# Prompt attention of a hybrid encoder step: scores in four column groups of 32, keys on partitions by block transposes on VectorE, one list of parts for every engine

## The chip, the cores and the metric

The kernel runs on one core of one Trainium2 chip. The metric is the device time of one execution in microseconds (us): the median of three runs of the kernel before is 3856.28 us (3854.42 to 3856.79). Engines are named as in the profile: PE is TensorE's matmuls, PEld its weight loads, DVE is VectorE, ACT is ScalarE, POOL is GpSimd, SP is SyncE.

## The reference

The reference is one step of a two-layer encoder (an even layer with a gated delta rule beside multi-head latent attention, an odd layer with a gated recurrence), for a prompt of 2048 tokens and a sample of 64. The change touches one piece: the attention of the prompt in the even layer. All arrays are float32. Cut to that:

```
scale = (D_NOPE + D_ROPE) ** -0.5          # 64 + 32 = 96
k_chunk = k_pos // CHUNK                   # CHUNK = 64
def block(qb, pb):                         # 128 queries of 8 heads
    s = einsum('bqhd,bkhd->bhqk', qb, k) * scale
    mask = k_chunk[None, :] <= (pb // CHUNK)[:, None]
    p = softmax(where(mask, s, -inf), axis=-1)
    return einsum('bhqk,bkhd->bqhd', p, v) # v: 64 wide
o_b = attention(q_b, k_b, v) * silu(z_b)
```

A query sees every key of its own chunk of 64 tokens and of all earlier chunks. The queries come from a latent of 384 columns: `q_b = rmsnorm(cq) @ w_uq`, with a rotation of the last 32 columns of each head.

## The kernel before

The work is written out by hand, engine by engine, with semaphores between the engines; no scheduler sets the order. The prompt is 16 tiles of 128 queries (`NT`); tile m sees m+1 tiles of 128 keys, so the work of a tile grows from 1 to 16 key tiles. `kT` holds the keys transposed, two halves of four heads with 96 rows (one half is named `shared` in the profile), `V` the values, both already in SBUF when `attention` begins. For each tile and each head:

- TensorE writes the scores of 128 queries to `sps`, in banks of 512 keys (L1542). A float32 matmul runs as two passes, so each stands twice in the profile.
- VectorE takes the row maxima of each bank out of PSUM (L1701); the last 64 columns of a tile's own block count for the later 64 queries alone, so they have an instruction of their own (L1703). A small reduction joins the maxima and negates them (L1706).
- ScalarE computes the exponentials with the maxima as bias and sums them as it goes (L1630, L1633); a zeroed corner of `Pr`, written once by GpSimd (L1490), stands for the keys that are not seen.
- TensorE transposes the weights, 128x128 at a time, into two PSUM banks (L1558), one for each head of a pair. ScalarE copies one bank out (L1644), VectorE the other (L1711).
- TensorE multiplies the values, the two heads of a pair side by side in two column groups of 64 (L1571); ScalarE copies the result out (L1666).

Four pairs make a tile. Beside them, once a tile: the queries of the next tile (transposes L1503, matmuls L1510, scaling L1616, rotation L1689 to L1693, transposes L1516, copies L1621), and for the last tile the reciprocal of the sums (L1716, L1718), the gate (L1721), its transposes (L1522) and the gated product (L1730), which SyncE stores. Scores are asked for one pair ahead of the transposes (`pair`), so VectorE and ScalarE work on the next pair while TensorE turns this one. Two PSUM banks outside the scores and one spare serve the once-a-tile steps.

Before the loop a stage of its own builds `kT` and `V` (`keys` in the listing); GpSimd's only work there is to start the load of `w_uq`.

## Time and profile before

| what | value |
|---|---|
| median of three runs | 3856.28 us |
| the profiled execution's own time | 3852.64 us |
| its span, first to last instruction | 3850.9 us |
| mean granted clock of TensorE | 0.975 |
| busy over the span: PE, PEld, DVE, ACT, POOL | 94%, 67%, 44%, 33%, 4% |
| first scores of the attention to the end of its last gated product | 1441 to 2088 us |

The profiled execution is 1.74 us longer than its span and 3.64 us shorter than the median of the runs. The busy shares are averages over stages that differ; the attention is a sixth of the span. A matmul's duration in the profile includes its way through the array, so matmuls overlap and durations don't add up to time; the distance between starts, or the busy time of a group divided by its count, tells the rate. "The granted clock" is the share of full speed (2.4 GHz) that TensorE was granted; the lower of its two levels is 1.2 GHz.

### The profile page before, as it was taken

The page shows a single profiled execution, that of the slowest core. Times are in us where ns is not written, and L with a number is a line of the kernel's source. Part 1 is how long each engine was busy: PE and PEld are TensorE (multiplying, and loading weights), DVE is VectorE, ACT ScalarE, POOL GpSimd, SP SyncE. Part 2 cuts the span into 40 slices and gives each one's busy share as a digit, 9 for nine tenths or more (in the row PEclk, how much of TensorE's full clock was granted, in tenths as well). Part 3 has the DMA queues.
Part 4 walks back from the last instruction along what each step waited for, and adds up shares of the span by engine and source line. Part 5 has one row for each costly group of instructions (what it writes and reads, how often), then busy time and mean ns, then how long its engine had stood idle before and what let it go on. Part 6 is the DMA issues. An engine that isn't in the chain of part 4 may idle for free. (4 is left out here: it accounts for less than half of the span.)

```text
span 3850.9 us, 64024 instructions
## 1 busy us (share of the span) xinstructions
PE 3632.5 (94%) x25552; PEld 2574.5 (67%) x25552; DVE 1711.8 (44%) x4404; ACT 1261.8 (33%) x3117; POOL 167.8 (4%) x193
## 2 busy tenths in 40 slices
PE   6999999978997979999999998999999999799998
PEld 3777777757886535666665445767767776677775
DVE  1443343445663235655554222122122112599996
ACT  1111111125663226655553011122122212355553
POOL 0000000011111000000000000000000000000100
PEclk8999999989998989999999999999999999899999
DMA  7111111143311020000003563111111111434333
GB/s 293 47 54 47 60 46 46 44 105 105 97 49 47 3 61 32 25 17 17 14 9 122 203 229 110 71 71 54 65 71 65 56 70 65 181 115 165 140 131 118
DMA packets 123795, 319.68 MB, mean 83 GB/s; under 512 B 39016, under 2 KB 57368, under 8 KB 118360
## 3 DMA queue, kind: packets, MB, share of 16 engines
q1 hardware_dynamic: 120840, 290.58, 20.9%
q0 software_dynamic: 2768, 26.47, 2.4%
q8 instruction: 134, 2.20, 0.2%
q14 instruction: 53, 0.43, 0.1%
HBM read 207.26 MB, written 109.74 MB: 82 GB/s over the span
## 5 line engine op out<-in xcount | busy, mean ns | idle before, releaser
L2378 PE MATMUL e_p<-e_hT,w_ahead 128*128 128x128 f32 x3264 | 411.1, 276 | 3.5 <-DMA shared<-w_in_o 3.5
L2378 PEld LDWEIGHTS e_p<-e_hT,w_ahead 128*128 128x128 f32 x3264 | 389.7, 193 | 11.5 <-issue 11.5
L535 PEld LDWEIGHTS a_p<-a_hT,w_even 128*128 128x128 f32 x3264 | 368.6, 193 | 9.4 <-issue 7.7
L535 PE MATMUL a_p<-a_hT,w_even 128*128 128x128 f32 x3264 | 368.8, 276 | 1.3 <-DVE a_hT L318 1.3
L550 PE MATMUL a_p<-w_even,a_hT 128*128 128x512 f32 (+2 forms) x1024 | 369.5, 521 | 0.0
L550 PEld LDWEIGHTS a_p<-w_even,a_hT 128*128 128x128 f32 x1024 | 193.7, 190 | 164.3 <-issue 115.2
L1701 DVE TENSOR_REDUCE q_mx<-q_sps 128x1 f32<-128x512 f32 (+4 forms) x320 | 181.5, 583 | 215.6 <-PE q_sps L1542 214.7
L2770 PE MATMUL h_b<-h_w,h_oT 128*128 128x512 f32 x512 | 236.6, 596 | 0.0
L2225 PE MATMUL c_b<-shared,c_oc 128*128 128x512 f32 x512 | 225.8, 601 | 10.8 <-DMA c_oc<-scr_ob 10.8
L2329 ACT ACTIVATE e_r<-e_p 128x512 f32<-128x512 f32 x66 | 39.4, 597 | 518.7 <-PE e_p L2384 299.0
L1630 ACT ACTIVATE q_P<-q_sps,q_mx 128x512 f32<-128x512 f32 (+4 forms) x320 | 190.6, 602 | 20.3 <-DVE q_mx L1706 15.5
L2425 DVE TENSOR_SCALAR e_fg<-e_sg,k_lb 128x128 f32<-128x128 f32 x136 | 36.4, 341 | 355.9 <-ACT e_sg L2329 355.9
L2225 PEld LDWEIGHTS c_b<-shared,c_oc 128*128 128x128 f32 x512 | 97.3, 192 | 138.0 <-issue 132.5
L2384 PE MATMUL e_p<-w_ahead,e_hT 128*128 128x512 f32 x384 | 170.0, 592 | 0.0
L1558 PE MATMUL q_t<-k_ident,q_P 128*128 128x128 f32 x1088 | 156.5, 278 | 10.6 <-ACT q_PT L1644 7.7
L2378 PE MATMUL e_p<-e_hT,shared 128*128 128x128 f32 x1088 | 166.4, 276 | 0.0
L574 DVE SCALAR_TENSOR_TENSOR a_cv<-a_xp,k_cw,a_cv 128x128 f32<-128x128 f32 x612 | 165.2, 346 | 1.8
L1558 PEld LDWEIGHTS q_t<-k_ident,q_P 128*128 128x128 f32 x1088 | 124.2, 141 | 56.8 <-issue 25.9
L1571 PE MATMUL q_o<-q_PT,V 128*64 128x128 f32 x2176 | 151.6, 280 | 7.5 <-DVE q_PT L1711 2.4
L2378 PEld LDWEIGHTS e_p<-e_hT,shared 128*128 128x128 f32 x1088 | 143.8, 193 | 0.0
L1571 PEld LDWEIGHTS q_o<-q_PT,V 128*64 128x64 f32 x2176 | 117.5, 137 | 38.7 <-issue 27.3
L1644 ACT COPY q_PT<-q_t 128x512 f32<-128x512 f32 (+3 forms) x160 | 83.3, 521 | 181.8 <-PE q_t L1558 181.1
(461 smaller groups left out, 5770.5 us busy)
## 6 DMA issues: line engine op xcount, KB each, us to landing
scr_qkg<-e_r SPq DMA_DIRECT2D x68, 512.0 KB, 2.6
h_rq<-scr_qkg SPq DMA_DIRECT2D x17, 2048.0 KB, 10.5
scr_iz<-e_r SPq DMA_DIRECT2D x34, 512.0 KB, 2.6
scr_qkv<-a_cv SPq DMA_DIRECT2D x17, 768.0 KB, 3.2
d_sc<-scr_qkv SPq DMA_DIRECT2D x17, 768.0 KB, 4.6
wa<-w_ada SPq DMA_DIRECT2D x8, 1536.0 KB, 16.4
w_ahead<-w_ada POOLq DMA_DIRECT2D x8, 1536.0 KB, 7.9
w_ahead<-w_in_o POOLq DMA_DIRECT2D x6, 2048.0 KB, 10.2
```

The source lines that it names most:

```text
L535: mm = pe.matmul(bank[g][:, (c % 4) * P:(c % 4 + 1) * P], w[:, k, c * P:(c + 1) * P], hT[:, p, k, :], start=k == 0, stop=k == KD - 1)
L550: mm = pe.matmul(dst[:, 0:b - a], hT[:, p, k, :], w[:, k, a:b], start=k == 0, stop=k == KD - 1)
L574: u = dve.scalar_tensor_tensor(out=cv[:, p, c, :], in0=xp[:, c, j:j + P], scalar=cw[:, j, c:c + 1], in1=cv[:, p, c, :], op0=ALU.mult, op1= ...
L1558: mm = pe.transpose(tps[p][:, i % 4 * P:(i % 4 + 1) * P], Pr[:, slot(z, 2 * j + p), i * P:(i + 1) * P], ident[:, :])
L1571: mm = pe.matmul(ops[p * DV:(p + 1) * DV, 0:P], V[0:rows, i, 2 * j + p, :], PT[0:rows, n, p, i % 4 * P:(i % 4 + 1) * P], start=i == 0, sto ...
L1630: a = act.activation(Pr[:, s, lo:hi - own], flat[:, at + lo:at + hi - own], ACT.Exp, bias=mx[:, p, 7:8], accum_out=ls[:, z.m % 2, h, b:b + 1])
L1644: act.copy(PT[:, z.turned(j, b) % 2, 0, 0:w], tps[0][:, 0:w]).then_inc(pt_a, 1)
L1701: u = dve.tensor_reduce(mx[:, p, 1 + b:2 + b], flat[:, at + lo:at + hi - own], AX, ALU.max)
L2225: mm = pe.matmul(bank[2 * p + j][:, :], oc[:, p, k, :], w[:, k, j * 512:(j + 1) * 512], start=k == 0, stop=k == KD - 1)
L2378: mm = pe.matmul(bank[n % 4][:, c * P:(c + 1) * P], w[k][:, a:a + P], hT[:, p, k, :], start=k == 0, stop=k == KD - 1)
L2384: mm = pe.matmul(bank[n % 4][:, :], hT[:, p, k, :], w[k][:, n * 512:(n + 1) * 512], start=k == 0, stop=k == KD - 1)
L2770: mm = pe.matmul(bank[4 + j][:, :], oT[:, p, k, :], w[:, k, j * 512:(j + 1) * 512], start=k == 0, stop=k == KD - 1)
```

## The change

The scores of a head are computed in another layout. The 128 queries are four groups of 32 (u); the 128 keys of a tile are four groups of 32 (i). A matmul has 32 queries as stationary columns and the keys of group i of every tile as moving columns, and writes to partitions 32i to 32i+31. So partition 32i+q holds query q of group u against the keys of group i, and the columns hold 32 keys for each tile. Sixteen matmuls make a head, four for each u. A 97th row of keys and queries carries the mask: a product of 1 and -1e30 for keys that are not seen; GpSimd writes these rows and clears them from tile to tile.

In this layout a transpose of 32x32 blocks, which VectorE has, puts the keys on the partitions in the order that `V` has: `STREAM_TRANSPOSE` goes from `Pr` to `PT` in SBUF. TensorE's transposes and the copies out of PSUM fall away. In exchange a query's maximum is spread over four partition groups: VectorE copies three groups' partial minima to the first (they are negated), reduces them, and copies the result back to the other three. The sums of the four groups are added by four small matmuls with `fold`.

Every engine runs over one list of parts: a part is a whole head up to 8 key tiles, and half a head (two of the four query groups) above. TensorE is up to three parts ahead (`SLOTS`), VectorE takes the maxima of part s+2, transposes part s, then gathers and spreads the maxima of part s+2. The once-a-tile steps share one PSUM bank, `aux`, and stand at fixed heads of a tile.

VectorE at the full size (16 key tiles) before, the gate of the last tile but one and one head behind it (`q_ls` and `q_l` are sums, `q_rc` their reciprocals, `q_G` the gate, `q_sps` scores, `q_mx` maxima, `q_t` the PSUM bank of transposes, `q_PT` the weights with keys on partitions):

```order
L1716 TENSOR_REDUCE q_l<-q_ls 128x8
L1718 RECIPROCAL q_rc<-q_l 128x8
L1721 TENSOR_TENSOR q_G<-q_zb,q_rc 128x512
L1701 TENSOR_REDUCE q_mx<-q_sps 128x1 x4
L1703 TENSOR_REDUCE q_mx<-q_sps 64x1
L1706 TENSOR_REDUCE q_mx<-q_mx 128x1
L1711 COPY q_PT<-q_t 128x512 x2
```

And the same place in the changed kernel, the gate and one part, which is half a head (`q_low` are the groups' minima, `q_top` the joined ones, `q_P` the weights in SBUF, `q_aux` the shared bank):

```order
L1723 RECIPROCAL q_rc<-q_aux 128x8
L1727 TENSOR_TENSOR q_G<-q_zb,q_rc 128x512
L1694 TENSOR_REDUCE q_low<-q_sps 128x2
L1717 STREAM_TRANSPOSE q_PT<-q_P 128x2x16x32
L1700 COPY q_low<-q_low 32x2 x3
L1704 TENSOR_REDUCE q_top<-q_low 32x2
L1707 COPY q_top<-q_top 32x2 x3
```

A pair of heads at this size had 16 instructions on VectorE and has 36 in its four parts; the copies out of PSUM became transposes within SBUF, and each part has seven small instructions that depend on one another in three steps.

TensorE at the full size before (`q_o` is the output bank, `q_qT` the queries):

```order
L1558 MATMUL q_t<-k_ident,q_P 128x128 x8
L1571 MATMUL q_o<-q_PT,V 64x128 x16
L1542 MATMUL q_sps<-kT,q_qT 128x512 x4
L1558 MATMUL q_t<-k_ident,q_P 128x128 x16
L1571 MATMUL q_o<-q_PT,V 64x128 x8
```

And in the changed kernel at the same size (`q_ls` are the sums, `q_fold` adds the four groups, `q_aux` is the shared bank):

```order
L1575 MATMUL q_o<-q_PT,V 64x128 x16
L1564 MATMUL q_sps<-shared,q_qT 32x512 x16
L1520 MATMUL q_aux<-q_ls,q_fold 32x8 x4
L1564 MATMUL q_sps<-shared,q_qT 32x512 x8
L1575 MATMUL q_o<-q_PT,V 64x128 x16
```

The transposes (L1558) are gone; the scores of a part are eight matmuls of 32 stationary columns where a head had four of 128, and the values of a pair follow three and four parts after its scores.

The diff, cut to what the text speaks of:

```diff
+            for half in kT:
+                hidden = half[HQ:HQ + 1, :, :].rearrange("p h (t c) -> p h t c", c=P)
+                pool.memset(hidden[:, :, :, 0:CH], 0.0)
+                pool.memset(hidden[:, :, :, CH:P], UNSEEN)
...
+        Pr = sb(f"{tag}_P", [P, 2, PARTS, 512])
+        PT = sb(f"{tag}_PT", [P, 4, NT, P])
+        low = sb(f"{tag}_low", [P, HELD, PARTS, PARTS])
+        top = sb(f"{tag}_top", [P, HELD, PARTS])
+        ls = sb(f"{tag}_ls", [P, 2, PARTS, HB])
+        fold, rc = sb(f"{tag}_fold", [P, B]), sb(f"{tag}_rc", [P, HB])
         G = sb(f"{tag}_G", [P, HB * DV])
         oU = sb(f"{tag}_oU", [P, 2, PAIRS, P])
...
+        sps = ps(f"{tag}_sps", [P, 2 * SLOTS, 512])
+        aux, ops = ps(f"{tag}_aux"), ps(f"{tag}_o")
...
+                self.kt = m + 1
+                self.n = B * self.kt
+                self.wide = 128 if self.kt <= 4 else 256 if self.kt <= 8 else 512
+                self.own = 4 if self.kt <= 8 else 2
+                self.parts = PARTS // self.own
+                self.s0 = prev.s0 + HB * prev.parts if prev else 0
...
+            pool.memset(qT[HQ:HQ + 1, :, :, 0:CH], 1.0)
+            pool.memset(qT[HQ:HQ + 1, :, :, CH:P], 0.0).then_inc(ones, 1)
+            def unmask(m, half):
+                pool.wait_ge(sc_r, sizes[m].exps(4 * half + 3))
+                pool.memset(kT[half][HQ:HQ + 1, :, m * P + CH:(m + 1) * P], 0.0).then_inc(seen, 1)
...
+            def scores(z, h, part):
+                if part == 0:
+                    pe.wait_ge(qT_out, 2 * z.m + 1 + h // 4)
+                    if h == 0:
+                        since(pe, seen, 2 * z.m - 1)
+                        pe.wait_ge(ones, 1)
+                    if h == 4:
+                        since(pe, seen, 2 * z.m)
+                keys = kT[h // 4][0:HQ + 1, h % 4, :].rearrange("p (t c) -> p t c", c=P)[:, 0:z.kt, :]
+                since(pe, exp_r, z.slot(h, part) - SLOTS + 1)
+                to = z.scores_of(h, part)
+                for u in range(z.own):
+                    at = (part * z.own + u) * B
+                    for i in range(4):
+                        mm = pe.matmul(to[i * B:(i + 1) * B, u, :].rearrange("p (t c) -> p t c", c=B), qT[0:HQ + 1, z.m % 2, h, at:at + B],
+                                       keys[:, :, i * B:(i + 1) * B], start=True, stop=True)
+                mm.then_inc(sc_r, 1)
...
+            def products(z, j, n, of):
+                if n == 0:
+                    pe.wait_ge(pt_r, no(z, 2 * j) + 2)
+                    since(pe, oU_r, z.m * PAIRS + j)
+                mm = None
+                for c in range(z.kt * n // of, z.kt * (n + 1) // of):
...
+            for s in range(len(parts_in_order) + 4):
+                if s in begins:
+                    between(*begins[s])
+                if s < len(parts_in_order):
+                    scores(*parts_in_order[s])
+                for n, back in enumerate((3, 4)):
+                    if s - back in turned_by:
+                        products(*turned_by[s - back], n, 2)
...
+            def exps(z, h, part):
+                n, s = no(z, h), z.slot(h, part)
+                act.wait_ge(top_r, s + 1)
+                since(act, pt_r, n - 1)
+                if h == 0 and part == 0:
+                    since(act, folded, z.m - 1)
+                of = z.scores_of(h, part)
+                for u in range(z.own):
+                    at = part * z.own + u
+                    a = act.activation(Pr[:, n % 2, at, 0:z.n], of[:, u, :], ACT.Exp, bias=top[:, s % HELD, u:u + 1],
+                                       accum_out=ls[:, z.m % 2, at, h:h + 1])
                 a.then_inc(exp_r, 1)
...
+            def maxima(z, h, part):
+                s = z.slot(h, part)
+                dve.wait_ge(sc_r, s + 1)
+                dve.tensor_reduce(low[:, s % HELD, 0, 0:z.own], z.scores_of(h, part), AX, ALU.max, negate=True).then_inc(part_r, 1)
+
+            def lowest(z, h, part):
+                s = z.slot(h, part)
+                dve.wait_ge(part_r, s + 1)
+                for i in range(1, 4):
+                    u = dve.tensor_copy(low[0:B, s % HELD, i, 0:z.own], low[i * B:(i + 1) * B, s % HELD, 0, 0:z.own])
+                u.then_inc(gathered, 1)
+                dve.wait_ge(gathered, s + 1)
+                since(dve, exp_r, s - HELD + 1)
+                dve.tensor_reduce(top[0:B, s % HELD, 0:z.own], low[0:B, s % HELD, :, 0:z.own].rearrange("p i u -> p u i"), AX, ALU.min).then_inc(low_r, 1)
+                dve.wait_ge(low_r, s + 1)
+                for i in range(1, 4):
+                    u = dve.tensor_copy(top[i * B:(i + 1) * B, s % HELD, 0:z.own], top[0:B, s % HELD, 0:z.own])
+                u.then_inc(top_r, 1)
+
+            def turned(z, h, part):
+                n = no(z, h)
+                if part == 0:
+                    since(dve, pv_r, n // 2 - 1)
+                to = PT[:, n % 4, 0:z.kt, :].rearrange("p t (u q) -> p u t q", q=B)
+                dve.wait_ge(exp_r, z.slot(h, part) + 1)
+                own = slice(part * z.own, (part + 1) * z.own)
+                u = dve.transpose(to[:, own], Pr[:, n % 2, own, 0:z.n].rearrange("p u (t k) -> p u t k", k=B))
+                if part == z.parts - 1:
+                    u.then_inc(pt_r, 1)
+
...
+            for s, (z, h, part) in enumerate(parts_in_order):
+                following = parts_in_order[s + 2] if s + 2 < len(parts_in_order) else None
+                m, begun = begins.get(s + 2, (0, None))
+                if begun == 3 and m:
+                    gates(m - 1)
+                if begun == 5 and after(sizes[m]):
+                    rotate(m + 1)
+                if following:
+                    maxima(*following)
+                if begun == 5 and m:
+                    gated(m - 1)
+                turned(z, h, part)
+                if following:
+                    lowest(*following)
...
```

## Rows read from the trace of the kernel before

**Rows 1.** Windows: stretch, length, busy us by engine, granted clock, DMA share, GB/s

```profile
1441.00:1452.00 11.00, 9.80 (x35) 6.15 (x35) 3.22 (x16) 5.27 (x22) 0.00 (x0) 0.69 0.00 0
1452.00:1500.00 48.00, 41.31 (x242) 26.62 (x243) 28.01 (x95) 32.22 (x117) 0.00 (x0) 0.93 0.10 32
1500.00:1703.00 203.00, 196.26 (x1356) 130.67 (x1356) 121.95 (x304) 130.44 (x415) 0.00 (x0) 1.00 0.07 23
1703.00:2088.00 385.00, 374.73 (x2687) 245.85 (x2683) 219.06 (x447) 215.69 (x642) 0.00 (x0) 1.00 0.07 24
```

**Rows 2.** Waits in 1426 to 2090: us in total, times, longest

```profile
DVE q_mx L1701 <- PE q_sps L1542: 214.7, 217, 5.8
```

**Rows 3.** Groups by form, attention stage, TensorE: count, busy us, mean ns

```profile
L1558 PE MATMUL q_t<-k_ident,q_P 128*128 128x128 f32 x1088 | 156.5, 278 | 10.6 <-ACT q_PT L1644 7.7 <-ACT q_qT L1621 1.5
L1571 PE MATMUL q_o<-q_PT,V 128*64 128x128 f32 x2176 | 151.6, 280 | 7.5 <-DVE q_PT L1711 2.4 <-issue 2.4 <-ACT q_PT L1644 0.7
...
L1542 PE MATMUL q_sps<-shared,q_qT 96*128 96x512 f32 x224 | 107.7, 606 | 1.8 <-ACT q_P L1630 1.1 <-ACT q_P L1633 0.7
...
L1510 PE MATMUL q_t<-q_wu,q_cqT 128*128 128x384 f32 x96 | 38.5, 541 | 0.6 <-ACT q_cqT L1611 0.6
L1510 PE MATMUL q_sps<-q_wu,q_cqT 128*128 128x384 f32 x96 | 33.7, 487 | 0.0
...
L1522 PE MATMUL q_t<-k_ident,q_G 128*128 128x128 f32 x64 | 10.5, 287 | 0.0
```

**Rows 4.** The same view: VectorE groups that the change removes or keeps

```profile
L1701 DVE TENSOR_REDUCE q_mx<-q_sps 128x1 f32<-128x512 f32 x192 | 132.8, 692 | 178.3 <-PE q_sps L1542 177.7
...
L1721 DVE TENSOR_TENSOR q_G<-q_zb,q_rc 128x512 f32<-128x512 f32 x16 | 11.1, 692 | 0.7 <-DVE q_rc L1718 0.2
...
L1701 DVE TENSOR_REDUCE q_mx<-q_sps 128x1 f32<-128x64 f32 x32 | 6.9, 217 | 11.6 <-PE q_sps L1542 11.4
...
L1718 DVE RECIPROCAL q_rc<-q_l 128x8 f32<-128x8 f32 x16 | 3.3, 203 | 0.5
```

**Rows 5.** The same view: ScalarE, GpSimd

```profile
L1630 ACT ACTIVATE q_P<-q_sps,q_mx 128x512 f32<-128x512 f32 x192 | 131.2, 687 | 10.4 <-DVE q_mx L1706 6.5
...
L1630 ACT ACTIVATION_READ_ACCUMULATOR q_P<-q_sps,q_mx 128x1 f32 x320 | 64.4, 201 | 0.0
...
L1630 ACT ACTIVATE q_P<-q_sps,q_mx 128x64 f32<-128x64 f32 x32 | 10.1, 316 | 2.7 <-DVE q_mx L1706 2.4
...
L1490 POOL MEMSET q_P<- 64x1024 f32 x4 | 3.6, 951 | 47.6 <-POOLq L95 47.6
```

**Rows 6.** Timeline of VectorE, a chunk's row maxima: start us, us

```profile
1441.50 0.22 DVE L1701 TENSOR_REDUCE q_mx<-q_sps 128x1 f32<-128x64 f32 x1 [2.82 <-PE q_sps L1542]
1441.74 0.23 DVE L1703 TENSOR_REDUCE q_mx<-q_sps 64x1 f32<-64x64 f32 x1
1442.00 0.15 DVE L1706 TENSOR_REDUCE q_mx<-q_mx 128x1 f32<-128x2 f32 x1
```

**Rows 7.** Timeline of VectorE near the start: two small instructions

```profile
43.72 0.17 DVE L166 COPY k_mB<-md 128x8 f32<-128x8 f32 x1
43.79 0.16 DVE L167 TENSOR_TENSOR k_gg<-md,k_cols 128x8 f32<-128x8 f32 x1
```

**Rows 8.** Groups by form, whole span: VectorE from SBUF to SBUF

```profile
L2875 DVE TENSOR_TENSOR h_qe<-h_rq,h_EG 128x1024 f32<-128x1024 f32 x17 | 20.7, 1218 | 0.0
...
L2421 DVE COPY e_hTr<-e_hT 128x1024 f32<-128x1024 f32 x17 | 11.7, 687 | 9.6 <-PE e_p L2384 9.6
...
L2883 DVE COPY h_ED<-h_EG 128x8 f32<-128x8 f32 x1 | 0.2, 155 | 0.0
```

**Rows 9.** Timeline of TensorE in the delta rule: two column groups of 64

```profile
942.78 0.27 PE L997 MATMUL d_b<-d_S,d_wT 128*64 128x128 f32 x1
942.78 0.27 PE L998 MATMUL d_b<-d_S,d_qe 128*64 128x128 f32 x1
942.89 0.27 PE L997 MATMUL d_b<-d_S,d_wT 128*64 128x128 f32 x1
```

More of the change, by code:

```diff
@@ new lines, in scores_of @@
+            def scores_of(self, h, part):
+                at = self.at(h, part)
+                return flat[:, at:at + self.own * self.wide].rearrange("p (u k) -> p u k", u=self.own)[:, :, 0:self.n]
+        sizes = []
+        for m in tiles:
+            sizes.append(Size(m, sizes[-1] if sizes else None))
+        heads_in_order = [(z, h) for z in sizes for h in range(HB)]
+        parts_in_order = [(z, h, part) for z, h in heads_in_order for part in range(z.parts)]
+        begins = {z.slot(h, 0): (z.m, h) for z, h in heads_in_order}
@@ L1452, in _ @@
+        turned_by = {z.slot(2 * j + 1, z.parts - 1): (z, j) for z in sizes for j in range(PAIRS)}
+        after = lambda z: sizes[z.m + 1] if z.m + 1 < len(sizes) else None
+        no = lambda z, h: z.m * HB + h
         @block.sync
@@ L1483, in _ @@
             store(len(tiles) - 1)
-            for p in range(min(2, len(tiles))):
+            for p in range(2):
                 sp.wait_ge(stored[p], (len(tiles) + 1 - p) // 2 * 16)
@@ L1597, in _, with between @@
-            latents(0)
-            queries(0)
-            queries_T(0)
-            scores(sizes[0], 0)
-            scores(sizes[0], 1)
-            for z in sizes:
-                for j in range(PAIRS):
-                    pair(z, j)
+            def between(m, h):
+                if h == 1 and after(sizes[m]):
+                    latents(m + 1)
+                if h == 2 and after(sizes[m]):
+                    queries(m + 1, 1)
+                if h == 3 and m:
+                    sums(m - 1)
+                if h == 4 and after(sizes[m]):
+                    queries(m + 1, 0)
+                if h == 5 and m:
+                    gates_T(m - 1)
+                if h == 6 and after(sizes[m]):
+                    queries_T(m + 1, 0)
+                if h == 7 and after(sizes[m]):
+                    queries_T(m + 1, 1)
```

340 lines of the change are left out of this document (109 added, 231 removed).

## The prediction

> **What bounds the kernel now.** I read the windows first: from the first scores to the end of the last gated product, 647 us, TensorE's matmuls are busy for 86 to 97% of each stretch, and VectorE and ScalarE for 29 to 67% [rows 1]. The waits agree: VectorE waits 214.7 us for scores in the stage [rows 2]. So TensorE bounds the attention, at nearly every size of tile. The groups say with what [rows 3]: transposes 156.5 us, values 151.6 us, scores of full banks 107.7 us in one half of the heads (the other half reads alike), queries 38.5 + 33.7 us, and four small groups of at most 10.5 us. Outside the attention nothing changes that the next stage waits for but the moment of its start, so the change of the stage is the change of the kernel.
>
> **TensorE after.** The transposes go (156.5 us). The scores keep their columns if four column groups run side by side: a head has 16 matmuls of 32 stationary columns in two passes, 8 rounds of four, each with 32 columns per key tile. The trace has two groups of 64 columns side by side: the matmuls of two groups start within the same hundredth of a microsecond, and the next of the same group 0.11 us later for 128 columns [rows 9], which is 0.86 ns a column. So a round costs 0.0275 us per key tile, and a head 0.22 us per key tile: 3.5 us at 16 key tiles, about what it costs today (8 passes of 107.7/224 = 0.48 us, 3.8 us [rows 3]). Four groups at once the trace does not show: the bounds are four side by side, or two by two (twice the time, 8 x 136 x 0.22 = 239 us more; 136 is the sum of key tiles over the 16 tiles). I take four, as the pair shows no loss. Values stay: 151.6/1088 = 0.14 us per key tile and head. The once-a-tile work is at most 72.2 + 4 x 10.5 = 114 us, 0.9 us a head (128 heads). With 0.3 us a head for the changes between groups of 32 and of 64 columns (an allowance of mine, about two matmuls' lengths of 0.27 us beyond their 0.11 us step [rows 9]), a head costs TensorE 1.2 + 0.36 us per key tile (1.6, 4.1 and 7.0 us at 1, 8 and 16), over all 8 x (16 x 1.2 + 0.36 x 136) = 545 us.
>
> **VectorE after**, term by term. There are 192 parts (64 of whole heads, 128 of halves) and 8 x 128 x 136 = 139,264 columns to go through.
> - Maxima: 512 columns take 692 ns and 64 take 217 ns [rows 4], so 1.06 ns a column and 0.149 us an instruction: 147.6 + 28.6 = 176 us.
> - Block transposes, which no row shows. The nearest are a float32 copy from SBUF to SBUF, 687 ns for 1024 columns, and a two-operand instruction, 1218 ns; a copy of 8 columns takes 155 ns [rows 8]. By these a column costs 0.52 or 1.05 ns: 101 or 174 us in all. Half that pace, 2.1 ns, would be 320 us. I take 174: the maxima and the two-operand instruction share that pace, and only the plain copy has the other. (The Trainium skill, "Vector Engine (DVE) Microarchitecture Reference", § The reshape front-end and per-opcode configuration, says a transpose sustains one element per cycle per lane. No row here shows it; by that page the estimate is 174 as well, and the gain of a copy's pace is out.)
> - Gathering and spreading: six copies and a reduction a part, about 155 ns each [rows 6, 8]. How close they follow one another decides. Small instructions on the same partitions start 0.07 us apart though each lasts 0.17 [rows 7]. But where the second reads from another partition (L1703 from row 64, after L1701 from row 0), it starts only 0.02 us after the first has ended, and an instruction that waits for the one before starts 0.03 us after its end [rows 6]. All six copies change the partition they read or write. So 7 x 0.155 + 4 x 0.02 + 3 x 0.03 = 1.255 us a part, 241 us. Overlapped it would be 0.745 us, 143 us. I take 241. (The Trainium skill, "VectorE: DVE Perf Modes", § Two Vector instructions with no wait between them, states this as a rule: an instruction whose input or output starts in another group of 32 partitions than the last starts when every earlier one has finished. The trace agrees: 0.02 us after the end in rows 6 against 0.07 us from start to start in rows 7. By the rule 241, without it 143.)
> - The transposes may begin before the maxima end, by some 0.09 us [rows 7], or not: -17 to 0, taken -9.
> - What stays: queries' rotation, reciprocal, gate and gated product, seven groups of 3.3 to 11.1 us [rows 4], 48 us.
>
> Sum: 176 + 174 - 9 + 241 + 48 = 630 us. A head costs 2.1 us at 1 key tile, 4.0 at 8, and 5.8 and 7.7 at 9 and 16, where two parts pay the fixed cost twice. So VectorE is above TensorE at 1 key tile (2.1 against 1.6), level at 8 (4.0 against 4.1), and above from 9 on (7.7 against 7.0 at 16). It becomes the bound.
>
> **ScalarE** has four exponentials a head: at most 4 x (687 + 201) ns = 3.6 us at 16 key tiles and 4 x (316 + 201) = 2.1 us at 1 [rows 5]; overlapped it is less. Its copies of transposed weights go. It hides behind VectorE but for the smallest tiles, where it is near. GpSimd: the zeroed corner (3.6 us [rows 5]) goes from the stage; four clears of 4096 elements on one partition come into the stage ahead, some 4 x 3.8 us by the rate of 951 ns for 1024, behind a DMA issue and beside TensorE's work there. If that cover were gone, 15 us would show. The small clears from tile to tile have the half of a tile to run in. SyncE's list is the same.
>
> **Around the loop.** At the start the queries share one bank: +1 us. At the end the last pair's values follow the last transposes: 2 x 16 x 0.14 = 4.5 us, and the reciprocal and gate wait behind them: 5 us in all. Waits added: the gather waits for the maxima, and behind it on VectorE stand the next maxima, for which ScalarE waits two parts later, so its depth hides them. For the parts of 1 to 8 key tiles, where TensorE and VectorE are within 10 to 30% and the once-a-tile steps come in lumps (half of the queries is 72.2/32 = 2.3 us at once, as long as a head), I add a third of a microsecond for each of 64 parts, 20 us; from none to 0.9.
>
> Sum for the stage: 630 + 1 + 5 + 20 = 656 us against 647 in the trace. With 2 us off for the end's gate work counted in both, +7 us on the profiled execution's 3852.64 us: 3860 us. That execution is 3.6 us under the median of the runs, which I leave out, as it is within what I can resolve. A change of under 0.2% (7.7 us) is not told from none here.
>
> **Rivals.**
> - *VectorE is cheaper than I count.* Copies that overlap (-98) or transposes at a copy's pace (-73) put VectorE at 532 to 557 us, below TensorE's 545 at most sizes. The bound goes back to TensorE with its own dead times: about 545 + 25 + 25 for sizes where VectorE is still above, 595 against 647, so 3800 us. For it: the rows of small instructions [rows 7]. Against: rows 6.
> - *Slower: the small tiles stall on TensorE's clock.* In the first window TensorE was busy 89% and had 0.69 of the clock, in the second 86% and 0.93 [rows 1]. TensorE is fed by VectorE now and idles in every head. If 1 to 8 key tiles run at 0.7, their TensorE work, 8 x (8 x 1.2 + 0.36 x 36) = 180 us, becomes 257, against VectorE's 200: +57, 3910 us. It decides from a granted clock of 0.9 (180/0.9 = 200). Against: the later windows hold 1.00, and a late TensorE is a busy one.
> - *Column groups run two by two, or transposes at half pace*: +239 on TensorE (784 against 545) or +146 on VectorE. Either ends near 4000 us. Nothing in the trace speaks for it.
>
> **Chances.** VectorE bound as counted 0.62 (its own range 3835 to 3890), cheaper 0.15, small tiles 0.15, near 4000 0.08. The first case splits to a third faster (0.20), three tenths level (0.19), the rest slower (0.23), because its stalls, its overlap and its price each carry 15 us or more. Faster: 0.20 + 0.15 = 0.35; within 0.2%: 0.19; slower: 0.23 + 0.15 + 0.08 = 0.46. The range of 8 in 10 is 3800 to 3915: it leaves out half of the cheap case and the case near 4000.
>
> **What will show it.** Right: VectorE busy over 90% from 9 key tiles on and waiting little; the copies about 0.17 us apart; a transpose of 1024 columns near 1.2 us; TensorE's scores of a half head near 1.8 us. A transpose near 0.7 or copies 0.07 us apart: the cheap case. A granted clock under 0.9 between 1450 and 1640 us, or VectorE waiting for scores there: the slow one. A half head's scores taking 3.5 us or more: groups in pairs. If VectorE still waits for TensorE at 16 key tiles, the step that names the bound was wrong.

## The result and the profile after

The changed kernel takes 3884.36 us (median of four runs, 3880.36 to 3887.67) against 3856.53 us before (four runs, 3854.42 to 3859.79): the ratio is 1.0071, 95% interval 1.0054 to 1.0088. It is slower by 27.8 us. The forecast was 3860 us, with a range of 3800 to 3915.

| what | before | after |
|---|---|---|
| the profiled execution's own time | 3852.64 us | 3880.36 us |
| its span | 3850.9 us | 3878.6 us |
| mean granted clock of TensorE | 0.975 | 0.963 |
| attention's first queries asked for | 1426.38 us | 1429.48 us |
| first scores | 1440.98 us | 1444.47 us |
| end of the last gated product | 2087.7 us | 2117.6 us |

From first scores to the last gated product the stage takes 673.1 us, where the forecast had 656 and the kernel before 646.7. The two profiled executions stand 27.7 us apart: 3.1 us were lost before the stage began, 26.8 us in it, and 2.2 us came back behind it. Of the 3.1, some 2.9 arise in the sample's attention, which the change doesn't touch: it begins 0.3 us earlier than before and ends 2.6 us later. Its start had the lower granted clock after (TensorE's PEclk is the third figure from the end). The first row is of before, the second of after:

```profile
1231.00:1261.00 30.00, 23.09 (x177) 18.18 (x178) 8.35 (x17) 7.64 (x16) 6.95 (x6) 0.85 0.20 66
```

```profile
1231.00:1261.00 30.00, 23.94 (x171) 19.71 (x172) 7.75 (x16) 7.65 (x16) 6.95 (x6) 0.73 0.20 66
```

The windows of the stage after, as [rows 1]: the start, the tiles of few keys, the rest of the tiles of up to 8 key tiles, and from the first maxima over 9 key tiles to the end of the last transposes.

```profile
1445.00:1452.00 7.00, 5.34 (x105) 3.30 (x105) 3.55 (x19) 2.70 (x16) 0.00 (x0) 0.76 0.01 2
1452.00:1500.00 48.00, 35.08 (x645) 22.14 (x632) 37.65 (x169) 25.44 (x150) 1.54 (x5) 0.86 0.06 19
1500.00:1660.50 160.50, 138.45 (x2096) 90.17 (x2099) 142.79 (x441) 89.36 (x411) 3.37 (x11) 0.95 0.09 30
1660.50:2108.40 447.90, 360.89 (x3873) 181.12 (x3866) 407.97 (x1206) 183.20 (x588) 4.29 (x14) 0.93 0.07 23
```

VectorE (third busy figure) is busy 91% of the last window and TensorE (first) 81%; before it was 97% for TensorE in [rows 1]. The bound has changed hands. TensorE's granted clock, 1.00 from 1500 us on before, is 0.95 and 0.93 in the last two windows. VectorE's waits over the whole stage, where [rows 2] had 214.7 us:

```profile
DVE q_low L1694 <- PE q_sps L1564: 30.6, 30, 3.6
DVE q_rt L1685 <- ACT q_qb L1624: 11.3, 1, 11.3
DVE q_PT L1717 <- ACT q_P L1639: 7.6, 15, 1.0
```

And in the last window alone:

```profile
DVE q_low L1694 <- PE q_sps L1564: 16.3, 14, 3.6
```

VectorE's groups after, which answer to [rows 4] and to the terms of the forecast's sum (count, busy us, mean ns of one, idle time before them):

```profile
L1717 DVE STREAM_TRANSPOSE q_PT<-q_P 128x640 f32<-128x640 f32 (+11 forms) x192 | 177.5, 924 | 7.8 <-ACT q_P L1639 7.6
L1694 DVE TENSOR_REDUCE q_low<-q_sps 128x2 f32<-128x576 f32 (+15 forms) x192 | 175.2, 912 | 35.3 <-PE q_sps L1564 30.6
L1707 DVE COPY q_top<-q_top 32x2 f32<-32x2 f32 (+1 forms) x576 | 92.6, 161 | 12.0
L1700 DVE COPY q_low<-q_low 32x2 f32<-32x2 f32 (+1 forms) x576 | 91.8, 159 | 10.2
L1704 DVE TENSOR_REDUCE q_top<-q_low 32x2 f32<-32x8 f32 (+1 forms) x192 | 30.5, 159 | 6.7
```

The joining of the maxima costs 92.6 + 91.8 + 30.5 us busy and 12.0 + 10.2 + 6.7 us between its instructions: 243.8 us, more than the maxima or the transposes themselves. One part at 15 and 16 key tiles on VectorE, and three parts' scores on TensorE beside it:

```profile
2040.02 0.50 DVE L1700 COPY q_low<-q_low 32x2 f32<-32x2 f32 x3
2040.55 0.16 DVE L1704 TENSOR_REDUCE q_top<-q_low 32x2 f32<-32x8 f32 x1
2040.74 0.50 DVE L1707 COPY q_top<-q_top 32x2 f32<-32x2 f32 x3
2041.38 1.16 DVE L1694 TENSOR_REDUCE q_low<-q_sps 128x2 f32<-128x960 f32 x1
2042.46 1.17 DVE L1717 STREAM_TRANSPOSE q_PT<-q_P 128x960 f32<-128x960 f32 x1
...
2043.14 5.37 PE L1564 MATMUL q_sps<-shared,q_qT 97*32 97x512 f32 x48
```

Three copies in 0.50 us at 0.16 each start 0.17 us apart, so they follow one another without overlap. The transposes start 0.08 us before the maxima end. On TensorE 48 matmuls take 5.37 us, so the 16 of a half head take 1.79.

### The profile page after: what moved, and what is told of

It reads as the page before. It is cut to its first block and busy times, and to the rows that moved or that the text cites. A ratio compares the mean times of both kernels' runs of the same rounds, so it can differ in the third digit from the quotient of the medians.

```text
span 3878.6 us, 70294 instructions
## 1 busy us (share of the span) xinstructions
PE 3559.7 (92%) x28048; PEld 2471.8 (64%) x28048; DVE 1933.8 (50%) x5379; ACT 1179.1 (30%) x3085; POOL 189.0 (5%) x225
## 5 line engine op out<-in xcount | busy, mean ns | idle before, releaser
L1639 ACT ACTIVATE q_P<-q_sps,q_top 128x32 f32<-128x32 f32 (+15 forms) x512 | 243.4, 495 | 134.8 <-DVE q_top L1707 134.6
L1575 PE MATMUL q_o<-q_PT,V 128*64 128x128 f32 x2176 | 166.0, 303 | 62.8 <-DVE q_PT L1717 62.5
L1575 PEld LDWEIGHTS q_o<-q_PT,V 128*64 128x64 f32 x2176 | 133.3, 151 | 126.2 <-DVE q_PT L1717 88.1
L1694 DVE TENSOR_REDUCE q_low<-q_sps 128x2 f32<-128x576 f32 (+15 forms) x192 | 175.2, 912 | 35.3 <-PE q_sps L1564 30.6
L1717 DVE STREAM_TRANSPOSE q_PT<-q_P 128x640 f32<-128x640 f32 (+11 forms) x192 | 177.5, 924 | 7.8 <-ACT q_P L1639 7.6
L1564 PE MATMUL q_sps<-kT,q_qT 97*32 97x32 f32 (+15 forms) x2048 | 147.7, 423 | 20.8 <-ACT q_P L1639 20.7
L1564 PE MATMUL q_sps<-shared,q_qT 97*32 97x32 f32 (+15 forms) x2048 | 141.9, 412 | 12.0 <-ACT q_P L1639 11.7
L572 DVE TENSOR_SCALAR a_cv<-a_xp,k_cw 128x128 f32<-128x128 f32 x204 | 42.7, 295 | 204.7 <-ACT a_xp L484 204.7
```

The costliest lines, as they stand in the source:

```text
L1564: mm = pe.matmul(to[i * B:(i + 1) * B, u, :].rearrange("p (t c) -> p t c", c=B), qT[0:HQ + 1, z.m % 2, h, at:at + B], keys[:, :, i * B:(i ...
L1575: mm = pe.matmul(ops[p * DV:(p + 1) * DV, 0:P], V[:, c, 2 * j + p, :], PT[:, (2 * j + p) % 4, c, :], start=c == 0, stop=c == z.kt - 1)
L1639: a = act.activation(Pr[:, n % 2, at, 0:z.n], of[:, u, :], ACT.Exp, bias=top[:, s % HELD, u:u + 1], accum_out=ls[:, z.m % 2, at, h:h + 1])
L1694: dve.tensor_reduce(low[:, s % HELD, 0, 0:z.own], z.scores_of(h, part), AX, ALU.max, negate=True).then_inc(part_r, 1)
L1717: u = dve.transpose(to[:, own], Pr[:, n % 2, own, 0:z.n].rearrange("p u (t k) -> p u t k", k=B))
```

## The experiments

For every kernel the table has its time, the ratio to the kernel before with its interval, and three lengths from its trace: from the first row maxima to the first over 9 key tiles (small), from there to the end of the last transposes (large), and from there to the end of the last gated product (tail).

| kernel | us | ratio, 95% interval | small | large | tail |
|---|---|---|---|---|---|
| after | 3884.4 | 1.0071, 1.0054 to 1.0088 | 215.5 | 447.8 | 9.3 |
| e1_no_join | 3772.1 | 0.9781, 0.9766 to 0.9796 | 195.0 | 358.1 | 7.9 |
| e2_one_group | 3812.8 | 0.9881, 0.9866 to 0.9897 | 209.4 | 383.1 | 7.7 |
| e3_join_head | 3858.4 | 1.0001, 0.9992 to 1.0010 | 224.4 | 415.3 | 8.7 |
| e4_two_banks | 3886.8 | 1.0073, 1.0060 to 1.0087 | 218.5 | 445.6 | 8.4 |
| e5_tree | 3856.2 | 1.0000, 0.9991 to 1.0009 | 218.9 | 420.5 | 9.0 |
| e6_tree_head | 3830.0 | 0.9925, 0.9911 to 0.9938 | 218.8 | 396.8 | 8.8 |
| e7_filler | 3885.6 | 1.0071, 1.0057 to 1.0085 | 223.0 | 444.5 | 8.4 |
| e8_gated | 3823.6 | 0.9904, 0.9889 to 0.9919 | 207.0 | 398.5 | 9.0 |
| e9_lag | 3818.5 | 0.9901, 0.9886 to 0.9916 | 201.9 | 400.4 | 8.8 |
| e10_all | 3808.5 | 0.9869, 0.9854 to 0.9884 | 194.1 | 397.3 | 9.2 |
| e11_four | 3780.7 | 0.9802, 0.9788 to 0.9815 | 195.2 | 368.8 | 7.7 |
| e12_pieces | 3783.4 | 0.9803, 0.9790 to 0.9817 | 195.2 | 369.9 | 6.4 |

Two limits of this table: the kernel before was timed anew beside each group of runs, with medians of 3856.5 to 3859.8 us, so times from different groups compare to some 3 us. And each length comes from one profiled execution: the small tiles run the same instructions in e3 as in after, and took 224.4 us against 215.5.

### The joining of the maxima: e1, e2

```diff
-                dve.tensor_reduce(low[:, s % HELD, 0, 0:z.own], z.scores_of(h, part), AX, ALU.max, negate=True).then_inc(part_r, 1)
+                since(dve, exp_r, s - HELD + 1)
+                dve.tensor_reduce(top[:, s % HELD, 0:z.own], z.scores_of(h, part), AX, ALU.max, negate=True).then_inc(top_r, 1)
...
             def lowest(z, h, part):
+                return
```

> Left out: the joining of the four groups' maxima (six copies and a reduction a part); each partition uses its own group's maximum as bias, so the weights of the four groups don't fit together and only the time is read. Theory 1 (VectorE bounds the large tiles, and the 241 us of small copies are on its path): VectorE's work in the stage falls from 630 to 390 us, TensorE becomes the bound from 9 key tiles on; those tiles fall from 414 us to about 365 to 390, the smaller ones by some 10 us, the kernel to 3825 to 3855 us, ratio to before 0.992 to 0.9995. Theory 2 (TensorE still bounds, held by its granted clock of 0.91 to 0.95 there): at most 10 us less than 3884, ratio 1.0045 or more, and VectorE just waits longer.

The time fell by 112 us to 3772, more than either theory said. The large tiles lost 90 us and the small ones 20; VectorE now waits for TensorE. One line of its waits, and the window of the large tiles:

```profile
DVE q_top L1695 <- PE q_sps L1564: 169.9, 122, 4.5
```

```profile
1639.90:1998.00 358.10, 333.78 (x3889) 166.43 (x3889) 261.57 (x311) 177.81 (x593) 4.30 (x14) 1.00 0.08 28
```

TensorE is busy 93% there at a granted clock of 1.00. So theory 1 stands: the joining was on the path, and the clock of 0.93 of after was what a TensorE that waits for VectorE gets, not the reason that it waits for it. How much of the 90 us came back by way of the clock, this run doesn't separate. My price was too small in good part because I had set the large tiles at 414 us (from the spacing of the gates); from the first maxima they take 447.8.

The second run leaves the count of instructions and changes where the copies read and write (its row maxima go to `top`, and its reduction to `aside`):

```diff
-                    u = dve.tensor_copy(low[0:B, s % HELD, i, 0:z.own], low[i * B:(i + 1) * B, s % HELD, 0, 0:z.own])
+                    u = dve.tensor_copy(low[0:B, s % HELD, i, 0:z.own], top[0:B, s % HELD, 0:z.own])
...
-                    u = dve.tensor_copy(top[i * B:(i + 1) * B, s % HELD, 0:z.own], top[0:B, s % HELD, 0:z.own])
+                    u = dve.tensor_copy(aside[0:B, i, 0:z.own], aside[0:B, 0, 0:z.own])
```

> Same count of copies and reductions, but all copies read and write partitions 0 to 31, so nothing is joined (each partition's own group's maximum is the bias; only the time is read). Theory 1 (an instruction that changes its partition group waits for the end of the one before): the three copies start 0.07 us apart where they were 0.17, a part's joining falls from 1.26 to about 0.9 us, VectorE's work by 70 us, and the kernel by 20 to 45 us, to 3840 to 3864, ratio 0.996 to 1.002. Rival (small copies never overlap more than they do, whatever their partitions): starts stay 0.17 apart and the time at 3884, ratio 1.007.

```profile
1991.78 0.25 DVE L1702 COPY q_low<-q_top 32x2 f32<-32x2 f32 x3
1992.06 0.15 DVE L1705 TENSOR_REDUCE q_aside<-q_low 32x2 f32<-32x8 f32 x1
1992.25 0.29 DVE L1708 COPY q_aside<-q_aside 32x2 f32<-32x2 f32 x3
```

Three copies take 0.25 and 0.29 us where they took 0.50, so within one partition group they overlap (each lasts about 0.15 us, so they start 0.05 and 0.07 us apart), and the part's joining takes 0.76 us instead of 1.22 (rows of after above). That is an estimated 0.46 x 192 = 88 us of VectorE, and 71.5 us show in the time. The forecast's choice between 241 and 143 us for the joining is decided for 241: the change of partition group costs some 0.1 us a copy. (By the rule of the Trainium skill, "VectorE: DVE Perf Modes", § Two Vector instructions with no wait between them, an instruction whose input or output starts in another group of 32 partitions starts when all earlier ones have finished; the trace agrees in both kernels.)

### Fewer joinings and shorter ones: e3, e5, e6

One joining a head above 8 key tiles:

```diff
-                dve.tensor_reduce(low[:, s % HELD, 0, 0:z.own], z.scores_of(h, part), AX, ALU.max, negate=True).then_inc(part_r, 1)
+                u = dve.tensor_reduce(low[:, no(z, h) % HELD, 0, part * z.own:(part + 1) * z.own], z.scores_of(h, part), AX, ALU.max, negate=True)
+                if part == z.parts - 1:
+                    u.then_inc(part_r, 1)
...
+                if following and following[2] == 1:
+                    lowest(*following[:2])
                 turned(z, h, part)
-                if following:
-                    lowest(*following)
+                if following and following[0].parts == 1:
+                    lowest(*following[:2])
```

> One joining a head above 8 key tiles, where there were two (each over two query groups), and it stands ahead of the second half's transposes; nothing is left out. Theory 1: VectorE's work falls by 64 x 1.26 = 80 us, a head at 16 key tiles from 7.7 to about 6.5 us, below TensorE's 7.0; the tiles of 9 to 16 fall by 20 to 45 us, the kernel to 3840 to 3865, ratio 0.996 to 1.002. Rival (the loop of scores, second maxima, joining, two exponentials has no slack: the first half's exponentials wait for the second half's maxima): no gain, or up to 15 us slower, with ScalarE waiting for the joining and TensorE for ScalarE.

It came to 3858.4 us, as theory 1 said: the large tiles lost 32 us, while the small ones, which the edit doesn't touch, took 9 us more. The tree:

```diff
-                for i in range(1, 4):
-                    u = dve.tensor_copy(low[0:B, s % HELD, i, 0:z.own], low[i * B:(i + 1) * B, s % HELD, 0, 0:z.own])
+                dve.tensor_copy(low[0:2 * B, s % HELD, 1, 0:z.own], low[2 * B:P, s % HELD, 0, 0:z.own]).then_inc(halved, 1)
+                dve.wait_ge(halved, s + 1)
+                dve.tensor_copy(low[0:B, s % HELD, 2:4, 0:z.own], low[B:2 * B, s % HELD, 0:2, 0:z.own]).then_inc(gathered, 1)
...
+                dve.tensor_copy(top[B:2 * B, s % HELD, 0:z.own], top[0:B, s % HELD, 0:z.own]).then_inc(doubled, 1)
+                dve.wait_ge(doubled, s + 1)
+                dve.tensor_copy(top[2 * B:P, s % HELD, 0:z.own], top[0:2 * B, s % HELD, 0:z.own]).then_inc(top_r, 1)
```

> The joining as a tree, nothing left out: one copy of 64 partitions and one of 32 gather, one of 32 and one of 64 spread, so four copies a part instead of six, each waiting for the one before. Theory 1 (each small instruction takes its full 0.16 to 0.2 us on VectorE's path, since the copies don't overlap anyway, so that a dependent copy costs no more than an independent one): a part's joining falls from 1.27 to about 0.97 us, VectorE's work by 58 us, and the kernel by most of it, 40 to 60 us as in the run with the copies in one group: 3824 to 3844 us, ratio 0.9915 to 0.997. Rival (the waits between dependent copies cost what the two copies save): 3884, ratio 1.005 to 1.009.

```profile
1952.27 0.17 DVE L1700 COPY q_low<-q_low 64x2 f32<-64x2 f32 x1
1952.47 0.16 DVE L1702 COPY q_low<-q_low 32x4 f32<-32x4 f32 x1
1952.66 0.15 DVE L1705 TENSOR_REDUCE q_top<-q_low 32x2 f32<-32x8 f32 x1
1952.85 0.16 DVE L1707 COPY q_top<-q_top 32x2 f32<-32x2 f32 x1
1953.04 0.16 DVE L1709 COPY q_top<-q_top 64x2 f32<-64x2 f32 x1
```

Each step takes 0.19 to 0.20 us from start to start, five of them 0.93: a copy that waits for the one before costs 0.02 us more than one that only changes the partition group. But of VectorE's 58 us only 28 showed in the time, where 40 to 60 had been expected: the large tiles lost 27 us and the small ones nothing (218.9 against 215.5). So in the small tiles VectorE's work was not what set the pace, which theory 1 as I had written it did not say. Both together:

> The tree and one joining a head together, nothing left out. Theory 1: against the run with one joining a head alone (3858 us) VectorE loses another 128 x 0.3 = 38 us; the large tiles are then near TensorE's own pace and take less of it, so 15 to 35 us come back: 3823 to 3843 us, ratio 0.991 to 0.996. Rival (the large tiles are held by the loop scores, maxima, joining, exponentials and not by VectorE's work): no more than the 0.3 us a head of the loop in the 64 heads of those tiles, 3845 or more, no better than the tree alone.

3830.0 us, 27 us below the kernel before, as expected; again all of it in the large tiles (396.8).

### What holds the small tiles: e4, e7, e8, e9, e10

First the shared bank. A bank of the scores that parts of up to 4 key tiles leave free takes the latents and the queries of tiles 0 to 4:

```diff
+        free = sps[:, 1, :]
+        bank = lambda m: free if m <= 4 else aux
...
-                    mm = pe.matmul(aux[:, 0:384], cqT[:, k, :], wu[:, k, half * 384:(half + 1) * 384], start=k == 0, stop=k == 2)
+                    mm = pe.matmul(bank(m)[:, 0:384], cqT[:, k, :], wu[:, k, half * 384:(half + 1) * 384], start=k == 0, stop=k == 2)
```

> The latents and queries of tiles 0 to 4 go to a bank of the scores that parts of up to 4 key tiles leave free, so the once-a-tile steps of the small tiles are two chains on two banks instead of one on one; nothing is left out. Theory 1 (tiles of 2 to 5 key tiles are held by the chain of once-a-tile steps on the one shared bank, 23 to 27 us a tile against 19 to 23 before): 5 to 15 us less, 3869 to 3879, ratio 1.003 to 1.006. Rival (they are held by TensorE's granted clock of 0.85 there, or by VectorE's order): within 4 us of 3884.

No gain, where 5 to 15 us had been expected. What waits for the gated product is the turning of the queries (L1539 in after), which stayed on the old bank: between 1452 and 1550 us TensorE waited for it as long as before. After, then e4:

```profile
PE q_aux L1539 <- DVE q_obT L1735: 8.9, 3, 3.1
```

```profile
PE q_aux L1544 <- DVE q_obT L1740: 9.2, 3, 3.2
```

Then the clock, the forecast's slower rival:

```diff
+            def filler(n):
+                for _ in range(n):
+                    pe.matmul(sps[:, 5, :], ident[:, :], V[:, 0, :, :], start=True, stop=True)
...
                     scores(*parts_in_order[s])
+                    if s < 4 * HB - 3:
+                        filler(1)
...
```

> Matmuls whose result nobody reads (into a bank that the small parts leave free) fill TensorE's idle time at the stage's start (9 of them, 128x128 by 512 columns) and follow each head's scores in the tiles of 1 to 4 key tiles (29 of them); nothing is left out. Theory 2 (the small tiles lose their time to TensorE's granted clock, 0.84 to 0.90 between 1441 and 1550 us against 1.00 in most of before): the granted clock rises to 0.95 or more in these stretches, and the first five tiles take 3 to 10 us less in spite of the added work, 3874 to 3881 us. Theory 1 (they are held by VectorE's and ScalarE's small instructions, which run at their own pace): the clock may rise, the tiles don't get shorter, and the fillers cost up to 10 us: 3884 to 3896.

```profile
1441.00:1452.00 11.00, 10.79 (x127) 5.26 (x125) 4.37 (x21) 3.56 (x13) 0.00 (x0) 1.00 0.09 22
1452.00:1500.00 48.00, 44.53 (x692) 23.13 (x692) 36.06 (x165) 26.31 (x155) 1.56 (x5) 1.00 0.06 18
```

The granted clock is 1.00 in both windows, 2.4 GHz, where after had 0.84 and 0.86 (the second is in the windows of after above):

```profile
1441.00:1452.00 11.00, 6.99 (x145) 4.43 (x145) 4.80 (x23) 3.85 (x18) 0.00 (x0) 0.84 0.08 22
```

The small tiles took 223.0 us, not less. The fillers added 23 us to TensorE's busy time (202.4 against 178.9 us in the small tiles), so this run doesn't tell what a full clock without them would give. One hint: e3, whose small parts are those of after, took 224.4 us with a clock of 0.64 between 1452 and 1500 us and 0.86 over all its small tiles, where after had 0.86 and 0.92 and took 215.5. That is 9 us; the 57 us of the rival were for a clock of 0.7 over all of them, which no run had.

Then the order of the once-a-tile steps, on the version e6. Around 1505 us of its trace:

```profile
1504.91 0.43 DVE L1687 TENSOR_TENSOR q_rt<-q_qb,q_cs 128x256 f32<-128x256 f32 x1
...
1506.12 0.55 DVE L1696 TENSOR_REDUCE q_low<-q_sps 128x4 f32<-128x384 f32 x1
1506.59 0.68 DVE L1740 TENSOR_TENSOR q_obT<-q_aux,q_oU 128x512 f32<-128x512 f32 x1
...
1507.41 0.61 PE L1541 MATMUL q_aux<-k_ident,q_qb 128*96 128x128 f32 x4 [2.60 <-DVE q_obT L1740]
...
1508.07 0.58 ACT L1630 COPY q_qT<-q_aux 96x512 f32<-96x512 f32 x1 [3.56 <-PE q_aux L1541]
```

VectorE does the rotation, a row of maxima and the gated product (L1740) one after the other; TensorE waits 2.60 us for the last, ScalarE 3.56 us for TensorE, and the exponentials of the next head, whose maxima were joined at 1504.88, stand behind ScalarE's copy. Two edits take this apart. The gated product one part earlier:

```diff
-                if begun == 5 and m:
+                if begun == 5 and sizes[m].parts == 2:
                     gated(m - 1)
...
                 turned(z, h, part)
+                if begun == 4 and m and sizes[m].parts == 1:
+                    gated(m - 1)
```

> On the version with the tree and one joining a head (3830 us): in the tiles of up to 8 key tiles VectorE's gated product stands one part earlier, behind the transposes and ahead of the joining; nothing is left out. Theory 1 for the small tiles (VectorE does the rotation, a row of maxima and the gated product one after the other, TensorE's turning of the queries waits up to 2.8 us for the last of them because all share one bank, and ScalarE's exponentials stand behind the copy of the turned queries): each of some 7 tiles gets 1 to 2 us shorter, 3816 to 3825 us. Rival (these waits are slack, the small tiles are held by the depth of the list of parts): within 4 us of 3830.

And ScalarE's copies one part later:

```diff
-                for n in (1, 2) if s == 0 else (s + 2,):
-                    if n in begins:
-                        between(*begins[n])
+                if s + 1 in begins:
+                    between(*begins[s + 1])
```

> On the same version: ScalarE does its once-a-tile copies (latents, queries, turned queries) one part later in its list, so that the exponentials of one more part go ahead of them; nothing is left out. Theory 1b (ScalarE waits up to 6 us in its list for TensorE's queries while exponentials behind them are ready, and TensorE's next scores wait for those exponentials): the waits for the shared bank shrink, 1 to 1.8 us for each of 4 steps in 15 tiles as far as they are on the path; estimated 15 to 50 us, 3780 to 3815 us. Rival (ScalarE's waits are slack, or TensorE only waits for the copies instead): within 8 us of 3830, or slower.

> Both edits together. If both theories hold, the sum of both gains; if one wait hides behind the other, no more than the larger: 3770 to 3815 us.

The first gave 6.4 us (small tiles 218.8 to 207.0), within its estimate, the second 11.5 us (201.9), a little less than its lower end of 15; both together 21.5 us (194.1), a little more than their sum of 17.9. Neither moved the large tiles, so there ScalarE's waits were slack, and the second theory was half wrong. ScalarE's two longest waits for the shared bank between 1441 and 1700 us, e6 and then e9:

```profile
ACT q_qb L1626 <- PE q_aux L1531: 57.9, 18, 6.0
ACT q_qT L1630 <- PE q_aux L1541: 50.1, 19, 5.3
```

```profile
ACT q_qb L1626 <- PE q_aux L1531: 18.2, 15, 3.2
ACT q_qT L1630 <- PE q_aux L1541: 16.4, 14, 2.2
```

At 194.1 us the small tiles are as short as without any joining (195.0).

### The large tiles after that: e11, e12

```diff
-                for n, back in enumerate((3, 4)):
+                for n, back in enumerate((3, 4, 5, 6)):
                     if s - back in turned_by:
-                        products(*turned_by[s - back], n, 2)
+                        z, j = turned_by[s - back]
+                        if n < 2 * z.parts:
+                            products(z, j, n, 2 * z.parts)
...
```

> On the version with all edits so far (3809 us): above 8 key tiles the values of a pair come in four pieces, one behind each part's scores, instead of two of about 2 us; ScalarE copies their result two parts later. Nothing is left out. Theory (from 9 key tiles on the waits that are left, of 1.1 to 2.9 us each, end with scores that stand on TensorE behind a lump of values or of queries): about half of some 35 waits lose 1 us, 10 to 20 us in all, 3789 to 3799 us. Rival (TensorE's own work bounds these tiles, the order of its pieces doesn't matter): within 5 us of 3809.

3780.7 us: 27.8 us less (25.8 by the ratios to the kernel before), more than expected, all in the large tiles. The lumps were not the whole of it. TensorE's waits for transposed weights and VectorE's for scores between 1441 and 2040 us, e10 and then e11 (with ScalarE's wait for queries):

```profile
PE q_o L1577 <- DVE q_PT L1721: 56.6, 37, 4.5
...
DVE q_low L1695 <- PE q_sps L1566: 87.6, 73, 3.7
```

```profile
PE q_o L1577 <- DVE q_PT L1724: 17.3, 27, 3.7
...
DVE q_low L1698 <- PE q_sps L1566: 59.2, 77, 3.8
...
ACT q_qb L1628 <- PE q_aux L1531: 16.8, 15, 3.2
```

In two pieces, TensorE came early to the first half of a pair's values and waited for its last transposes with the next scores queued behind. In four, the first piece keeps its place in the list, but pieces of the pair before stand between the scores ahead of it, so TensorE comes to it later. (This reading is from the order of the list.) That wait lost 39 us and VectorE's wait for scores 28, which is what the time lost.

```diff
-                    queries(m + 1, 1)
+                    queries(m + 1, 1, 0, 384 // sizes[m].parts)
...
+                    if part and h in (2, 4) and after(z):
+                        queries(z.m + 1, int(h == 2), 192, 384)
```

> As the run with four pieces, and above 8 key tiles the queries of a half (6 matmul passes of 384 columns, 2.2 us) come as two pieces of 192 columns, each ahead of one part's scores. Theory: the 16 waits behind queries, about 2 us each, lose up to 1 us each, 5 to 15 us less than the run with four pieces. Rival (ScalarE, which copies only when the second piece is done, waits as much longer, or the six more weight loads a half cost it): within 5 us of that run, or slower.

3783.4 us, no gain over e11, where 5 to 15 us had been expected: ScalarE waits for the second piece instead, 43.4 us where it was 16.8.

```profile
ACT q_qb L1632 <- PE q_aux L1531: 43.4, 26, 3.2
```

The best version is e11: the change with the tree, one joining a head, the gated product earlier, ScalarE's copies later and the values in four pieces. It beats the kernel before by 2.0% (interval 1.85 to 2.12%).

## Why the prediction was right and where it was short

The mechanism was as forecast: VectorE takes the bound from TensorE, and the joining of the maxima is what it pays with. At 16 key tiles VectorE waited for scores only twice, 0.92 us in all. That the change would come out slower was no firm forecast (0.46 for slower, 0.35 for faster). The sum was 17 us short (656 against 673.1 us for the stage): the waits of the large tiles and the end lie above it, and VectorE's own work, 9 us under it, hides part of that.

| term of the sum, us | forecast | measured |
|---|---|---|
| maxima | 176 | 175.2 |
| block transposes | 174 | 177.5 |
| joining | 241 | 243.8 |
| overlap of maxima and transposes | -9 | about -20 |
| kept | 48 | 48.1 |
| VectorE's own work | 630 | about 621 |
| VectorE's waits in the loop | 20 | about 42 |
| start and end | 6 | 9.8 |

VectorE's own work is the busy time of the last four windows above, 592.0 us, and the 28.9 us between the instructions of the joining; the overlap is what the groups above and the kept ones exceed the busy time by, less 2.8 us that lie outside these windows. The loop lasts 215.5 + 447.8 us; what is left of it, 42 us, are waits: 21.6 us named in the small tiles (below), 16.5 in the large ones, and some 4 us of short gaps.

- **TensorE's 545 us.** In e1 TensorE is busy 509 us of a loop of 195.0 + 358.1 = 553 us, 93% of the large tiles. Four column groups do run side by side: 16 matmuls in 1.79 us are four rounds of 0.45 us for 512 columns, 0.87 ns a column against 0.86 in [rows 9]. The rival at 4000 us is out.
- **Transposes.** A mean of 924 ns where 174 us for 192 parts had said 906, and 1235 ns for 1024 columns (the mean of 24) where the two-operand instruction of [rows 8] had said 1218: right, and the cheap case with it out.
- **Joining.** Right to 1%, on the reading of [rows 6]; e2 is the run that decides it. The rival's 0.745 us a part leaves out the three gaps of 0.03 us that the 1.255 us contain; with them it would be 0.835 us, 160 us in all.
- **Overlap.** 0.08 us at a part's start as read from [rows 7], but a little more in sum than the 17 us that I had set as its end.
- **Small tiles.** The 20 us for 64 parts, put there as an allowance, were 22: 14.3 us for scores and 7.3 us for exponentials. That the sizes agree so well is luck: an allowance from none to 0.9 us a part could have met anything up to 58. Their cause, the once-a-tile steps, was named rightly, their place only by half: it is ScalarE's list, of which I wrote that it hides, and the gated product in VectorE's. Its work did hide (352 us of exponentials in a loop of 663); its waits in the list, 120.0 us for queries and 64.0 us for turned queries over the stage, did not.
- **Large tiles.** Here the sum was short. I let VectorE, as the bound, run without a wait from 9 key tiles on, beside a TensorE at full clock. It waited 16.3 us for scores [second fence of waits], 14 times, and TensorE's granted clock was 0.93. Twelve of the 14 waits, 15.7 us, stand behind stretches in which TensorE ran slowly (a granted clock of 0.50 to 0.68; 0.50 is the lower level, 1.2 GHz) after it had waited 1.7 to 2.6 us for transposed weights. The longest wait, and the same 24 matmuls of values one pair later, behind which VectorE did not wait for scores:

```profile
1866.03 2.83 PE L1575 MATMUL q_o<-q_PT,V 128*64 128x128 f32 x24 [2.16 <-DVE q_PT L1717]
1878.71 1.02 DVE L1694 TENSOR_REDUCE q_low<-q_sps 128x2 f32<-128x832 f32 x1 [3.62 <-PE q_sps L1564]
1883.99 1.53 PE L1575 MATMUL q_o<-q_PT,V 128*64 128x128 f32 x24 [1.90 <-DVE q_PT L1717]
```

```profile
1866.00:1874.50 8.50, 8.47 (x65) 5.48 (x65) 6.74 (x22) 1.29 (x4) 0.00 (x0) 0.50 0.00 0
1884.00:1891.00 7.00, 7.00 (x78) 4.42 (x82) 6.64 (x20) 1.38 (x5) 0.31 (x1) 1.00 0.22 70
```

TensorE works its list in order, so what is late in the values is late in the queries' six matmuls (2.2 us) and the scores behind them. The other two waits, at a full clock, are 0.21 and 0.37 us. This is read from the trace: no run holds the clock up in the large tiles and leaves the rest. In e11 the same list as in e10, in another order, took 28 us out of the large tiles; there TensorE's waits for transposed weights fell from 56.6 to 17.3 us.
- **The end.** 4.5 us of values were forecast at TensorE's usual step; the last pair's 64 matmuls took 6.58 us. TensorE had idled 4.63 us before, and the granted clock over them was 0.55:

```profile
2108.40 6.58 PE L1575 MATMUL q_o<-q_PT,V 128*64 128x128 f32 x64 [4.63 <-DVE q_PT L1717]
```

```profile
2108.40:2115.00 6.60, 6.60 (x72) 6.43 (x72) 0.00 (x0) 0.00 (x0) 0.00 (x0) 0.55 0.00 0
```

- **GpSimd's clears.** Hidden but for at most about 0.5 us: the sample's attention ended 2.57 us later than before, the stage with the clears 3.10 us.
- **The slow rival.** It named a price for a clock of 0.7 in the tiles of up to 8 key tiles, and 0.9 as the clock from which it would decide. After had 0.86 between 1452 and 1500 us and 0.95 from there to 1660.5, and VectorE's waits there were about the allowance. (The rival's 3910 us adds its 57 us to the kernel before; on the forecast's 3860 they would make 3917.) Against it I wrote that the later windows hold 1.00. They held 0.93, and it is there and at the end that the lower clock stands before the waits: 15.7 us, and 6.58 us of values where 4.5 were forecast.

## What to carry to other kernels

Count the small instructions of a join one by one where they change the partition group or wait for each other, not by their bytes: 192 joins of seven instructions cost more than all row maxima, and a third fewer joins of five instructions each was worth 54 us. When an engine becomes the bound by a few per cent, look next at the lists that the others work off in order: moving a gated product, four copies and a block of values by a part or two was worth another 49 us here.

## What the runs showed of the hardware

- A copy of a few columns on VectorE costs 0.17 us from start to start if it reads or writes another group of 32 partitions than the one before (after), and 0.05 to 0.07 us if not (e2); one that waits by a semaphore for the one before costs 0.19 to 0.20 us (e5). So a tree of four dependent copies and a reduction (0.93 us) was cheaper here than six copies across groups and a reduction (1.22 us).
- VectorE's transposes of 32x32 blocks in float32 go at 1235 ns for 1024 columns, the pace of its row maxima out of PSUM (1224 ns).
- TensorE's granted clock rose to 1.00 between 1441 and 1500 us with 38 matmuls that nobody reads, and the time stayed; without the joining it rose to 1.00 in the large tiles by itself. So a low clock in a stretch where TensorE waits for others is first an effect. It can cost time all the same: the last pair's values took 6.58 us at a clock of 0.55, on the way to the end, and in after's large tiles 12 of VectorE's 14 waits for scores stand behind stretches at 0.50 to 0.68.
